# Prompt attention on one core: the second softmax part of every other query tile is combined on POOL instead of DVE

### What does this kernel compute?

```python
def diff_attn_prompt(q, k, v, lam):
    T = q.shape[1]
    chunk_id = jnp.arange(T) // CHUNK
    outs = []
    for i in range(T // Q_BLOCK):
        qs, qe = i * Q_BLOCK, (i + 1) * Q_BLOCK
        s = jnp.einsum('bqhcd,bkhcd->bhcqk', q[:, qs:qe], k[:, :qe]).astype(jnp.float32)
        mask = chunk_id[None, :qe] <= chunk_id[qs:qe, None]
        p = jax.nn.softmax(jnp.where(mask, s, -jnp.inf), axis=-1)
        a = (p[:, :, 0] - lam * p[:, :, 1]).astype(v.dtype)
        outs.append(jnp.einsum('bhqk,bkhv->bqhv', a, v[:, :qe]))
    return jnp.concatenate(outs, axis=1)

def diff_output(o, g_norm, lambda_init, w_o):
    B, T = o.shape[:2]
    o = rms_norm(o, g_norm) * (1.0 - lambda_init)
    return o.reshape(B, T, DIFF_V) @ w_o
```

### What does the change do?

The steps with odd numbers are combined on POOL, by two instructions (multiply the second part by the factor, add it to the first) in place of DVE's one; DVE combines the even steps alone. `head_squares` is cut into eight pieces (the square and seven halvings), which run between the combines of the next head; the four weight splits that POOL did ahead of the stage now stand between the first four combines. Waits of PE and ACT follow the new counts.

```diff
-        def head_squares(h):
-
-            pool.wait_ge(o_free, PT * (h + 1))
-            tt(osq[:], oraw[h % 2][:], oraw[h % 2][:], ALU.mult).then_inc(heads_squared, 1)
-            pool.wait_ge(heads_squared, h + 1)
-            for k, half in enumerate((64, 32, 16, 8, 4, 2, 1)):
-                to = osq[:, :, 0:half] if half > 1 else ssA[:, PT * h:PT * (h + 1)].unsqueeze(2)
-                tt(to, osq[:, :, 0:half], osq[:, :, half:2 * half], ALU.add).then_inc(heads_summed, 1)
-                pool.wait_ge(heads_summed, 7 * h + k + 1)
-
-        for j in range(4):
-            split_lo(G_O2 + j)
-        for h in range(H_B - 1):
-            head_squares(h)
+        def head_squares(h, parts):
+
+
+            for k in parts:
+                if k == 0:
+                    pool.wait_ge(o_free, PT * (h + 1))
+                    tt(osq[:], oraw[h % 2][:], oraw[h % 2][:], ALU.mult).then_inc(heads_summed, 1)
+                else:
+                    half = 128 >> k
+                    to = osq[:, :, 0:half] if half > 1 else ssA[:, PT * h:PT * (h + 1)].unsqueeze(2)
+                    tt(to, osq[:, :, 0:half], osq[:, :, half:2 * half], ALU.add).then_inc(heads_summed, 1)
+                pool.wait_ge(heads_summed, 8 * h + k + 1)
+
+        def combine_short(s):
+
+            w = (step_of(s)[1] + 1) * P
+            r = s % 4
+            pool.wait_ge(factor_made, 2 * s + 2)
+            small(ts, PR[:, r, 1, 0:w], PR[:, r, 1, 0:w], gf[:, r:r + 1], None, ALU.mult)
+            small(tt, PR[:, r, 0, 0:w], PR[:, r, 0, 0:w], PR[:, r, 1, 0:w], ALU.add, done=short_combined)
+
+        for s in range(1, STEPS, 2):
+            combine_short(s)
+            if s < PT:
+                split_lo(G_O2 + s // 2)
+            h = (s - 3) // PT - 1
+            if h >= 0:
+                head_squares(h, {3: (0,), 5: (1, 2), 7: (3, 4), 1: (5, 6, 7)}[s % PT])
+        head_squares(H_B - 2, (5, 6, 7))
...
-        head_squares(H_B - 1)
+        head_squares(H_B - 1, range(8))
...
         def lead_weights(s):
-            pe.wait_ge(combined, s + 1)
+            pe.wait_ge((combined, short_combined)[s % 2], s // 2 + 1)
...
-            if 0 <= s < STEPS:
+            if 0 <= s < STEPS and s % 2 == 0:
                 combine(s)
```

More of the change, by code:

```diff
@@ L306, in encoder_step @@
     o_full = sem("o_full")
-    heads_squared = sem("heads_squared")
+    short_combined = sem("short_combined")
     heads_summed = sem("heads_summed")
@@ L1356, in output @@
                 act.wait_ge(o_out[h % 2], 16 * (h // 2))
-                act.wait_ge(heads_squared, h - 1)
+                act.wait_ge(heads_summed, 8 * (h - 2) + 1)
             nc.scalar.activation(oraw[h % 2][:, i, :], ps[:, 7, 0:P], ACT.Copy).then_inc(o_free, 1)
@@ L1830, in rest_weights @@
         def rest_weights(s):
-            pe.wait_ge(combined, s + 1)
+            pe.wait_ge(combined, s // 2 + 1)
             if s:
@@ L2560, in output_scales @@
         def output_scales():
-            dve.wait_ge(heads_summed, 7 * H_B)
+            dve.wait_ge(heads_summed, 8 * H_B)
             nc.vector.scalar_tensor_tensor(lsA[:, :, 1], lsA[:, :, 0], EPS, lsA[:, :, 0], ALU.mult,
```

### What does the profiler show before the change?

How to read it: one execution, slowest core, us unless ns; L and a number is a source line. 1 busy time by engine, 2 the same in 40 slices (tenths; PEclk the granted TensorE clock), 3 DMA queues, 4 the chain that set the end, 5 groups by cost and what they waited for, 6 DMA issues and landing times.

```text
span 2905.4 us, 39214 instructions
## 1 busy us (share of the span) xinstructions
PE 2803.4 (96%) x15484; PEld 2428.8 (84%) x15484; DVE 1166.5 (40%) x2079; ACT 865.6 (30%) x1513; POOL 1236.3 (43%) x654
## 2 busy tenths in 40 slices
PE   7999998999999999999999988998999999999997
PEld 7977756799899988997788867777798899989986
DVE  2153156462322232246544178854453322232245
ACT  2053241141222222222211056643141222222221
POOL 1211210253776577634212122233252875677645
PEclk9999998999999999999999999999999999999999
DMA  4111216110201211031344333485111102221021
GB/s 133 52 37 47 98 52 224 30 58 30 59 22 36 58 58 39 19 94 37 127 135 141 122 135 109 165 316 208 44 50 38 50 9 58 58 58 32 26 73 66
DMA packets 197372, 232.26 MB, mean 80 GB/s; under 512 B 8944, under 2 KB 141808, under 8 KB 195200
## 3 DMA queue, kind: packets, MB, share of 16 engines
q1 hardware_dynamic: 197248, 230.54, 24.6%
HBM read 184.90 MB, written 45.61 MB: 79 GB/s over the span
## 4 chain that ended last, share of the span: by engine, by line
PE 44%; DVE 4%; issue 1%; DMA 1%; ACT 1%; SPq 0%; POOL 0%; DVEq 0%; ACTq 0%
PE ps L1460 13%; PE ps L1478 12%; PE ps L1755 8%; PE ps L1647 3%; DVE stats L2482 1%; PE ps L1725 1%; PE ps L1858 1%; PE ps L1821 1%; PE ps L1892 1%; DMA o_scr<-oraw 1%; PE ps L1845 1%; PE ps L1450 1%; PE ps L1936 1%; DVE stats L2195 1%; PE ps L1921 1%
## 5 line engine op out<-in xcount | busy, mean ns | idle before, releaser
L1460 PE MATMUL ps<-xt,wsplit 128*128 128x384 f32 x5184 | 910.3, 335 | 13.0 <-DVEq L2222 5.1
L1460 PEld LDWEIGHTS ps<-xt,wsplit 128*128 128x128 f32 x5184 | 902.9, 188 | 17.9 <-issue 7.1
L833 POOL TENSOR_TENSOR wsplit<-raw,wsplit 128x1024 fp32r<-128x1024 f32 x144 | 354.7, 2469 | 937.1 <-ACT wsplit L1054 859.3
L1478 PE MATMUL ps<-wsplit,xt 128*128 128x512 f32 x3024 | 712.5, 395 | 4.2 <-DVE xt L1988 2.7
L1478 PEld LDWEIGHTS ps<-wsplit,xt 128*128 128x128 f32 x3024 | 568.7, 190 | 128.5 <-issue 6.5
L1755 PE MATMUL ps<-wsplit,HF 128*128 128x512 f32 x2016 | 468.7, 390 | 0.0
L1755 PEld LDWEIGHTS ps<-wsplit,HF 128*128 128x128 f32 x2016 | 377.3, 188 | 81.7 <-DVE x_res L2328 4.3
L2328 DVE TENSOR_TENSOR x_res<-x_res,ps 128x1024 f32<-128x1024 f32 x168 | 205.1, 1221 | 308.4 <-PE ps L1755 308.4
L2320 DVE TENSOR_SCALAR Hf<-ps 128x384 f32<-128x384 f32 x144 | 80.3, 558 | 499.1 <-PE ps L1460 498.4
L1259 ACT ACTIVATE Hf<-Hf 128x384 f32<-128x384 f32 x144 | 75.8, 526 | 428.3 <-DVE Hf L2320 428.3
L1647 PE MATMUL ps<-wsplit,hT 128*128 128x512 f32 x864 | 198.8, 392 | 0.0
(11 more groups left out here) (196 smaller groups left out, 2784.3 us busy)
## 6 DMA issues: line engine op xcount, KB each, us to landing
raw<-in_w_up SPq DMA_DIRECT2D x64, 512.0 KB, 5.4
raw<-in_w_down SPq DMA_DIRECT2D x64, 512.0 KB, 3.7
kq_scr<-kqst SPq DMA_DIRECT2D x64, 256.0 KB, 2.8
Kc<-in_cache_k SPq DMA_DIRECT2D x8, 2048.0 KB, 13.2
Vc<-in_cache_v SPq DMA_DIRECT2D x8, 2048.0 KB, 8.7
raw<-in_w_in_a SPq DMA_DIRECT2D x24, 512.0 KB, 3.8
out<-kvs SPq DMA_DIRECT2D x36, 256.0 KB, 2.2
raw<-in_w_kv SPq DMA_DIRECT2D x16, 512.0 KB, 4.4
```

The lines of the kernel that those rows point to most:

```text
L833: nc.gpsimd.tensor_tensor(wsplit[:, slot, 1, :], raw[:, slot, :], wsplit[:, slot, 0, :].bitcast(F32), ALU.subtract).then_inc(lo_done, 1)
L1460: last = nc.tensor.matmul(ps[0:M, b, 0:GW], st, xt[:, c, k, ng * GW:(ng + 1) * GW], start=(k == 0 and i == 0), stop=(k == KT - 1 and i == 2))
L1478: last = nc.tensor.matmul(ps[:, u % 6, :], xt[:, a, 2 * j + k, tok:tok + P], wsplit[:, (g + j) % 4, c, k * 512:(k + 1) * 512], start=(j == ...
```

### How long did it take before?

| what | before |
|---|---|
| time, median of 3 runs | 2903.61 us (2903.26 to 2908.57) |
| the profiled execution's own time | 2907.96 us |
| its span | 2905.4 us |
| PE busy | 2803.4 us (96%) |
| DVE busy | 1166.5 us (40%) |
| ACT busy | 865.6 us (30%) |
| POOL busy | 1236.3 us (43%) |
| prompt attention, from the trace | about 1692 to 1897 us of the span |
| in these 205 us: PE, DVE, ACT, POOL busy | 180.4, 177.3, 142.1, 52.2 us |

### What was expected?

No engine alone was taken to set prompt attention's 205 us, but a chain of waits between PE, DVE and ACT. With 3 us saved and 7 us added, 4 us on 2903.61 gave 2907 us, range 2897 to 2917 (8 in 10).

### Did it help?

The kernel now needs 0.58% more time.

The changed kernel is slower, outside the predicted range of 2897 to 2917 us:

| | before | after |
|---|---|---|
| median time | 2903.26 us (5 runs, 2900.15 to 2908.57) | 2922.42 us (5 runs, 2916.96 to 2924.23) |
| ratio | | 1.0058, 95% interval 1.0046 to 1.0070 |
| span of the profiled run | 2905.4 us | 2922.4 us |
| first 1024-key maxima to the first turn of the sample queries | 208.6 us | 224.0 us |

The account below looks back on a forecast made before the run.

Parts of the forecast that it names:

- 3 us saved: Prompt attention: moving the 256-key combine off DVE saves 1 us in each of three heads; elsewhere the outgoing-transfer wait hides it.
- 7 us added: Prompt attention: POOL's two-input adds hold up DVE's small instructions, 1 us in each of seven heads.
- the 512-key pair: POOL's multiply and add, bounded by 1.271 us each, run over DVE's next factor; some 0.5 us reach the path.
- freed DVE time brings little here: Prompt attention: 32 combines leave DVE, under 24 us of busy time; little of it was expected on the path.
- squares behind the 384-key pair: Behind the 384-key combine, a 1.271 us POOL halving runs beside DVE's next factor: again about 0.5 us.

### Why was the prediction wrong, and what of it held?

The prediction saw 3 us saved and 7 us added on 2903.6 us, about 2907 us: in each of seven heads 0.5 us because POOL's pair (multiply and addition) for the 512-key step holds DVE's next factor, and 0.5 us because POOL's halvings behind the 384-key step hold another. The change measured 2922.4 us against 2903.3.

**The main cause.** The change made POOL and DVE stand in each other's way in two places of every head, and no gain from DVE's shorter work showed. In the first, POOL's addition for the 512-key step starts behind DVE's 1024-key combine and is held, and PE waits for it, 7.1 us in all with the waits of the last head. In the second, POOL's halvings of the squares now run beside DVE's next factor and 640-key combine and hold both (in some heads the square itself holds another factor); PE's waits for DVE's copies of turned weights rose from 11.4 to 19.5 us. Giving the 512-key combines back to DVE took the kernel from 2922.4 to 2914.8 us; letting POOL's squares read one operand instead of two, in otherwise the same order, took that on to 2908.9 us, with PE's waits for DVE's copies down from 20.9 to 13.2 us. Together that is 13.6 of the 19.2 us between the medians 2903.3 and 2922.4. In ratios to the kernel before, whose own median rose to 2905.7 us in the later runs, the way is 1.0058, 1.0040, 1.0011; the first two intervals overlap (1.0046 to 1.0070, 1.0026 to 1.0054), the third (1.0001 to 1.0021) is clear of both. Executions at the same mean granted clock, 0.984, go the same way: their spans were 2915.1 us with the change (one execution), 2911.6 to 2913.0 with the 512-key combines back, 2904.9 to 2907.7 with one-operand squares as well, and 2902.9 to 2905.8 before. How the sum divides between the two places is not settled: the kernel with one-operand squares and the 512-key pair on POOL took 2915.9 us, but there POOL's additions had one operand too.

**Not contradicted: freed DVE time brings little here.** The prediction held that DVE's shorter work (under 24 us) would hardly reach the path. With the 128-, 256- and 384-key combines on POOL, 12.9 us off DVE by their durations before (0.343, 0.657 and 0.610 us, eight each), and the holds by the squares mostly gone, the kernel took 2908.9 us, ratio 1.0011: not faster. Not even the 3 us that were counted as saved showed. A gain hidden under a remaining cost is not excluded, since DVE was still held in the first head of that kernel.

**Right in kind, too small: squares behind the 384-key pair.** The prediction had 0.5 us a head for a halving that holds DVE's next factor. In one head after, the factor took 0.64 us instead of 0.22, the combine behind it 1.44 instead of 0.89, and the 1024-key maxima began 2.04 us after the factor's start. In a head before, with nothing in the way, it was 1.30 us:

```profile
1815.19 0.22 DVE L2490 SCALAR_TENSOR_TENSOR stats<-lsA,stats 128x1 f32<-128x1 f32 x1
...
1816.49 2.36 DVE L2482 TENSOR_REDUCE stats<-ps 128x1 f32<-128x1024 f32 x2 [0.15 <-ACT PR L1341]
```

In the other heads with halvings it was 2.0 to 2.7 us, so 0.7 to 1.4 us a head, because the 640-key combine behind the factor was held as well (1.43 to 1.87 us in these heads) and the prediction had counted the factor alone.

**Wrong: the 512-key pair.** This is the step that failed. The prediction bounded multiply and addition by 1.271 us each, charged 0.5 us for holding DVE's factor, and put PE's wait for the pair at nothing. (Two times 1.271 us from 1794.06 us end at 1796.60, not at about 1796.3 as it says; the 0.5 us do not hang on that.) The multiply took 1.56 us, and it did not hold the factor (0.22 us beside it). Then DVE's 1024-key combine started first, 0.22 us ahead of POOL's addition, which took 2.18 us; where DVE did not stand before it, in the last head, it took 1.26 us:

```profile
1909.18 1.26 POOL L989 TENSOR_TENSOR PR<-PR 128x512 f32<-128x512 f32 x1
```

PE waited 0.92 us in four of the middle heads, and in the last head 0.92, 0.99 (for the 384-key pair) and 1.49 us, since the pipeline drains there and nothing covers a POOL pair. So this term of the sum ran the other way round: POOL was the one held, and PE paid.

The Trainium skill, page "SBUF — State Buffer", section "Who interferes with whom", says that a DVE instruction with two SBUF inputs contends with a GpSimd instruction that reads SBUF, and of DVE's two-port modes that whoever issues first has the shared port pair for the whole instruction. The trace agrees where POOL came second (1.26 us became 2.18) and where POOL reads two operands and came first, as in the last head of the change:

```profile
1897.61 1.89 POOL L1004 TENSOR_TENSOR osq<-oraw 128x1024 f32<-128x1024 f32 x1
...
1897.90 1.62 DVE L2505 SCALAR_TENSOR_TENSOR stats<-lsA,stats 128x1 f32<-128x1 f32 x1
```

The factor ended at 1899.52 us, when the square was over. A POOL instruction with one operand held DVE for its first part alone: a factor that started 0.23 us into a one-operand square of 2.77 us was done 1.04 us into it, and the factor at 1803.55 us, 1.16 us into the multiply from 1802.39 to 1803.95, took its plain 0.22 us.

**Left out: the order of POOL's own work.** POOL now had work that PE waits for, so its place in POOL's queue counted. With the squares in one go ahead of the 256-key pair, PE waited 2.3 us for it in the second and in the last head, and that kernel, 512-key combines on DVE included, took 2917.4 us. With the pieces alone and every combine on DVE it was 2917.4 us as well: the 256-key combine then met the square and rose from 0.657 to 1.704 us. So moving the squares costs by itself, and it meets something else wherever it is put.

**Left out: the clock.** PE's granted clock went to half in six stretches of prompt attention after the change, in four before, 1.7 us each. A stretch at either level, by windows of the kernel before (PE, PEld, DVE, ACT, POOL busy, granted clock, DMA share, GB/s):

```profile
1757.00:1762.00 5.00, 4.67 (x43) 3.74 (x43) 4.06 (x9) 4.63 (x14) 0.18 (x1) 1.00 0.01 3
1782.00:1787.00 5.00, 4.67 (x30) 4.23 (x30) 3.25 (x7) 3.55 (x11) 0.00 (x0) 0.67 0.00 0
```

In both windows, which begin at like places of two heads, PE is busy for 4.67 us, but at a mean of 0.67 it does 30 matmuls instead of 43: in the second window it went from 2.4 to 1.2 GHz (0.50 in the two microseconds from 1784 us), and the same 14 products with the values took 2.95 us instead of 1.73. Over executions, a span at a mean granted clock of 0.984 was 2902.9 to 2905.8 us before and 2915.1 us after, so some 10 of the 17 us between the profiled spans stand at equal clock, and the others go with a lower one. That the added waits of PE bring the lower clock fits this but was not tested: behind a wait of 1.82 us for a DVE copy (to 1857.54 us) the clock fell, behind one of 1.91 us (to 1802.57 us) it did not.

**Open.** By the medians about 3 us (ratio 1.0011) stay with both places relieved. The profiled executions leave more: from the first 1024-key maxima to the first turn of the sample queries, less the clock loss (two-microsecond windows, 2 us times one minus the granted clock, summed), it was 201.8 us before, 213.7 after, 209.2 with the 512-key combines back and 206.0 with one-operand squares as well, so 4.2 of 12.0 us stay. The first head is 1.3 us longer in the trace of the change with the same clock loss; the weight splits moved between its combines there, and a 640-key combine took 2.96 us beside one of them. Before, the splits had held DVE in that head too (a factor took 2.28 us, an 896-key combine 3.27 us), in fewer places. That was not isolated.

### What carries over to other kernels?

Before work goes to an idle engine, look at what it will run beside, not only at how busy it is: here POOL's instructions and DVE's two-operand ones held each other (a 0.22 us factor took 1.62 us, a 1.26 us addition 2.18 us), and each one moved found a new partner to hold. Work that another engine waits for also needs a free queue in front of it: cheap bookkeeping such as the squares stops being harmless once a product stands behind it. And a saving counts only if the engine relieved is what the path waits for: in no kernel here did up to 19 us less of DVE's combines show as a gain.

### What was not expected of the hardware?

- POOL's multiply by a per-row factor was slower than its two-operand addition: 0.605 and 1.563 us for 128 and 512 columns, against 0.458 and (undisturbed) 1.26 us.
- The hold depends on POOL's operands. A two-operand POOL instruction held DVE's factor to its own end. A one-operand one held it for its first part (0.81 us instead of 0.22 for a factor that started 0.23 us behind a 2.77 us square; no delay 1.16 us behind the start of a 1.56 us multiply), but was itself delayed by DVE's combine (1.49 to 2.40 us).
